# A hybrid decoder trunk on eight cores: the MLP rate beside the state-only pass of the mixer, 1.009 to 0.72

### What is the reference?

```python
for l in range(DEPTH):
    h = rms_norm(x, attn_norm[l])
    mix, nk, nv, ns = mixer(h, k_bufs[l], v_bufs[l], states[l], pos0, n_prefix_valid,
                            w_in[l], att_sinks[l], lower_bounds[l], hgrn_out_norm[l])
    x = x + jnp.einsum('ble,ed->bld', mix, w_o[l])
    h = rms_norm(x, mlp_norm[l])
    u = jnp.square(jax.nn.relu(jnp.einsum('bld,df->blf', h, w_up[l])))
    x = x + jnp.einsum('blf,fd->bld', u, w_down[l])
return rms_norm(x, final_norm), ...
# the recurrence inside the mixer, per chunk:
S_new = exp(b_last) * S + einsum('bhsd,bhse->bhde', k * exp(b_last - b), v)
```

### What was edited?

One constant of `plan()`, the rate of MLP work per mixer step while the mixer is in a K tile, goes from 1.009 to 0.72. The other rates stay.

```diff
     rate_part = {0: 0.585, 1: 0.638, 3: 0.688, 4: 0.462}
-    rate_k, rate_s, rate_f = 1.009, 1.769, 2.061
+    rate_k, rate_s, rate_f = 0.72, 1.769, 2.061
```

### What does the profiler show before the change?

One profiled execution on the slowest core, in us unless ns is written; L12 is line 12 of the kernel. 1 busy time (PEld: TensorE's weight loads), 2 busy tenths in 40 slices (PEclk: granted clock), 3 DMA queues, 4 the chain that ended last, 5 costly groups with the idle time before them and its releaser, 6 DMA issues.

```text
span 2764.5 us, 53313 instructions; the slowest of 8 cores (2743.2 to 2764.5 us)
## 1 busy us (share of the span) xinstructions
PE 2472.7 (89%) x15968; PEld 1426.3 (52%) x16249; DVE 1518.7 (55%) x3176; ACT 1331.5 (48%) x3322; POOL 844.0 (31%) x1288
## 2 busy tenths in 40 slices
PE   2658899999999999999999999989898789999898
PEld 1325566565555555555555555545454445555454
DVE  0324466555555567555666555455465445567556
ACT  1535555555655533455555534444356655543312
POOL 2423322333333310334443312323344454320000
PEclk9879999999999999999999999989999989999999
DMA  8967637579667886689969662273235322245622
GB/s 141 143 103 151 188 136 187 150 191 198 135 140 138 210 211 212 159 208 189 168 150 215 169 225 91 72 222 108 87 108 174 107 85 85 61 119 163 202 95 96
DMA packets 268404, 414.15 MB, mean 150 GB/s; under 512 B 73200, under 2 KB 189088, under 8 KB 258336
## 3 DMA queue, kind: packets, MB, share of 16 engines
q1 hardware_dynamic: 170160, 334.44, 37.2%
q0 software_dynamic: 97968, 76.29, 22.8%
HBM read 405.04 MB, written 143.65 MB: 198 GB/s over the span
## 4 chain that ended last, share of the span: by engine, by line
PE 67%; ACT 9%; issue 7%; DMA 7%; DVE 5%; POOL 4%; ACTq 0%; SPq 0%; DVEq 0%; POOLq 0%
PE MB L1197 18%; PE MB L1205 17%; PE FB L977 14%; PE BB L1110 5%; DMA w_in_sb<-w_in 2%; PE FB L998 1%; PE FB L1022 1%; PE BB L982 1%; POOL ft L1839 1%; ACT uT L1450 1%; PE FB L1024 1%; PE BB L1078 1%; PE FB L1029 1%; PE MB L1007 1%; DMA hTm<-hp 1%
## 5 line engine op out<-in xcount | busy, mean ns | idle before, releaser
L1197 PE MATMUL MB<-hTm,wu 128*128 128x384 bf16 (+4 forms) x4608 | 711.5, 300 | 47.3 <-DMA hTm<-hp 39.5
L1205 PE MATMUL MB<-wd,uT 128*128 128x512 bf16 (+1 forms) x2716 | 701.7, 383 | 32.6 <-DVE xacc L1689 10.1
L1689 DVE SCALAR_TENSOR_TENSOR xacc<-MB,r2t,xacc 128x512 f32<-128x512 f32 (+1 forms) x720 | 531.3, 745 | 143.9 <-PE MB L1205 133.0
L977 PE MATMUL FB<-w_in_sb,hT 128*128 128x512 bf16 (+1 forms) x2433 | 554.3, 370 | 54.7 <-DMA w_in_sb<-w_in 41.3
L1682 DVE TENSOR_TENSOR uT<-uT 128x384 bf16<-128x384 bf16 (+4 forms) x576 | 263.1, 459 | 598.6 <-ACT uT L1450 596.3
L1197 PEld LDWEIGHTS MB<-hTm,wu 128*128 128x128 bf16 x4608 | 424.1, 99 | 276.2 <-issue 70.9
L1450 ACT ACTIVATE uT<-MB 128x384 bf16<-128x384 f32 (+4 forms) x576 | 245.1, 427 | 515.4 <-PE MB L1197 513.2
L1205 PEld LDWEIGHTS MB<-wd,uT 128*128 128x128 bf16 (+1 forms) x2880 | 269.0, 100 | 289.6 <-issue 49.3
L977 PEld LDWEIGHTS FB<-w_in_sb,hT 128*128 128x128 bf16 x2504 | 243.7, 99 | 301.7 <-issue 77.0
L1230 ACT ACTIVATE ft<-FB,sstat 128x512 f32<-128x512 f32 x135 | 92.8, 687 | 243.7 <-PE FB L977 238.7
L1110 PE MATMUL BB<-w_o_sb,tq 128*128 128x512 bf16 x695 | 168.9, 385 | 5.1 <-ACT tq L1375 2.8
(11 more groups left out here) (210 smaller groups left out, 3474.9 us busy)
## 6 DMA issues: line engine op xcount, KB each, us to landing
wu<-w_ub SPq DMA_DIRECT2D x136, 512.0 KB, 5.0
wd<-w_db SPq DMA_DIRECT2D x68, 1024.0 KB, 6.2
X<-x SPq DMA_DIRECT2D x53, 512.0 KB, 5.1
xp<-X SPq DMA_DIRECT2D x45, 512.0 KB, 4.6
xacc<-xp SPq DMA_DIRECT2D x43, 512.0 KB, 6.1
w_ub<-w_up POOLq DMA_DIRECT2D x40, 512.0 KB, 15.4
w_db<-w_dn POOLq DMA_DIRECT2D x20, 1024.0 KB, 23.5
x<-xacc SPq DMA_DIRECT2D x32, 512.0 KB, 4.8
```

The lines of the kernel that those rows point to most:

```text
L977: ins = e.matmul(FB[fb % 2][:, 0:c1 - c0], lhsT=hT[:, kc, :], rhs=w_in_sb[:, kc, c0:c1], start=(kc == 0), stop=(kc == 7))
L1197: ins = e.matmul(MB[m % 3][:, 0:ntok], lhsT=wu[:, kc, f0:f0 + 128], rhs=hTm[:, kc, s['c0']:s['c0'] + ntok], start=(kc == 0), stop=(kc == 7))
L1205: ins = e.matmul(MB[m % 3][0:np_, :], lhsT=uT[s['ui']][:, fc, s['off']:s['off'] + np_], rhs=wd[:, fc, half * 512:(half + 1) * 512], start= ...
L1689: e.scalar_tensor_tensor(out=xh, in0=MB[m % 3][0:np_, :], scalar=r2t[0:np_, t['g']:t['g'] + 1], in1=xh, op0=ALU.mult, op1=ALU.add).then_in ...
```

### What were the times without the change?

| | |
|---|---|
| median of 3 runs | 2774.18 us (2768.82 to 2793.97) |
| profiled execution, span of the slowest core | 2764.5 us (cores 2743.2 to 2764.5) |
| PE matmul busy | 2472.7 us, 89% |
| DVE busy | 1518.7 us, 55% |
| ACT busy | 1331.5 us, 48% |
| POOL busy | 844.0 us, 31% |
| chain that ended last | PE 67%, ACT 9%, issue 7%, DMA 7%, DVE 5%, POOL 4% |

### What happened to the run time?

Change in run time: +1.0%.

The changed kernel takes 2805.54 us in the median (2804.22 us at the least); the kernel before took 2777.21 us in the same session. The ratio is 1.0105, 95% interval 1.0068 to 1.0142: slower by about 29 us, where 2756 us had been forecast. Medians are over all executions, but ratios leave out those in which the cores of a die showed a lower granted clock and took longer. The profiled execution spans 2803.8 us on its slowest core, 2764.5 before. TensorE is 2506.8 us busy (2472.7 before), the other engines as before, and the DMA moves the same 414.15 MB.

A forecast was written before the change was run, and what follows sets the result against it. The prediction took TensorE's own work to bound the kernel almost everywhere. Hole filled -26, lower clock avoided -5, pass waits +10 and late loads +3 sum to -18 us: 2756 us, range 2733 to 2784 us.

The forecast's parts named there:

- the hole exists and is caused by the MLP running out: Early in the last part, 2100 to 2250 us, TensorE idles 35 us because the middle part's MLP has run out.
- the pass gives back only 10 us of what leaves it: In the state-only pass, some 59 us of MLP leave; doubled or tripled waits for POOL's kd cost 10 us.
- filling the hole returns 31 us: Early in the last part, 26 us of idle time come back, plus about 5 us from matmuls off the lower clock.
- Late loads, some 3 us: The last part's first tiles need the middle part's later stored output: one or two late loads, some 3 us.
- The strongest way to the other side: Delayed second middle group blocks the mixer at the last part's seventh tile; latency-bound pass loses 30 us, giving about 2795 us.

### Why was the prediction wrong?

The change takes MLP blocks away from the state-only pass of the mixer so that they fill a stretch early in the last part in which TensorE had idled. The forecast was 2756 us, 18 us faster; the kernel took 2805.5 us, 28 us slower than the 2777.2 us beside it (29 by the ratio). The main cause: the state-only pass is held by the chain of its own tiles. 50 us of MLP left it and it became 4.5 us shorter, and the same 50 us cost 35.2 us where they went.

**That the hole exists and is caused by the MLP running out: right.** Before, TensorE idled 35 us from 2100 to 2250 us at a granted clock of 0.84 to 0.93; after, it is busy 97.8 of the 100 us from 2100 to 2200.

**That the pass gives back only 10 us of what leaves it: the step that failed, and the main cause.** It was priced by letting one wait, that of the state update for kd from GpSimd, grow two- or threefold, as if TensorE were the bound and the waits a remainder. That wait did grow so, from 6.6 to 17.7 us on one core; the wait of the decay matmul for ScalarE, which had no term, grew from 4.4 to 27.0. The pass has a floor: each of its tiles runs through a chain over TensorE, ScalarE, GpSimd and VectorE, and the next tile's chain begins behind the end of the first. One plain turn takes 14.0 us on the trace: 9.4 us from the projection KP3 to the decay matmul KM, 4.4 us on to the state update KU, and the next KP3 right behind it. The kernel before stood at 15.1 us a tile, just 1.1 us above that. About 50 us of MLP left by the planned durations of the blocks (59 had been forecast), and the pass went from 319.0 to 314.5 us. TensorE's waits at KM and KU rose from 11 to 44.7 us on one core, and the granted clock over the pass fell from 0.97 to 0.94. Two runs show the floor. At a rate of 0.36, with 64 us less MLP still, the pass took 323.6 us, not shorter but longer, and a turn in which no matmul ran at the lower clock took 14.0 us. With one 1.27 us GpSimd operation moved out of the chain at the same rate of 0.72 the spacing fell from 14.0 to 12.6 us, the pass to 282.0 us and the ratio to before from 1.0105 to 1.0024; at the old rate the same edit shortened the pass by 14.2 us and not 32.5, and the time by 9 us and not 22. In a third run, with the next tile's KP3 issued ahead of KU, the wait at the chain's end was gone, the one at its middle grew from 27.0 to 32.3 us, and the time moved by no more than the noise.

The floor does not explain all: down to 14.0 us a turn, twenty turns could still have given back 22 us, and 4.5 came. The lower clock, told below, took some 6 us of the difference, by an estimate from the turns; the rest stays open.

**That filling the hole returns 31 us: about half of it came, a second term mis-sized.** 50 us of blocks cost 35.2 us behind the pass, so 15 us came back. Read from the output transposes, the first six tiles of the last part follow each other by 46.0, 45.2, 40.4, 34.7 and 33.7 us before and by 49.8, 44.7, 43.3, 63.8 and 33.7 us after (medians of the cores). The third and fourth took 32 us of additional blocks in for 2.4 us more: that is the hole being filled. The second took 3.8 us more for the same blocks. The fifth took 19 us of blocks and cost 29.1 us; the end of the middle part's MLP now falls there. On core 1 TensorE waited 14.8 us for VectorE in that tile, from 2200 to 2266 us; VectorE itself waited 11.2 us there for stores of xacc, the MLP's accumulator. With the load of the seventh tile asked for earlier, the fifth tile's time fell from 63.8 to 56.8 us. How much of the rest is that burst of stores and how much the lower clock behind it (0.81 from 2250 to 2300 us) was not tried apart.

**Late loads, some 3 us: about right.** The first transposes of the seventh tile waited 3.8 us on core 1. With the load asked for as soon as it could be, this wait went, the trace was 5.8 us shorter behind the pass, and the timed ratio did not change measurably (1.0100 beside 1.0105).

**The strongest way to the other side: half right.** It named both the pass being bound by its tiles in flight, with 30 us, and a blocked mixer, and gave 2795 us. The first happened, and more of it (some 45 us not given back). The second did not: in the static order the seventh tile's input is loaded just in time and the mixer is never blocked. With 30 us in place of 10 the forecast's own sum gives 2776 us, so the other 19 of the 2795 would have been the blocked mixer; that its 2795 us lies near the measured 2805.5 is in part luck. With both terms at their measured size the sum is -4.5 + 35.2 = +31 us, against 28 to 29 measured.

The lower clock made it worse. In the changed pass the down matmuls took 393 ns in place of 385 and the up matmuls 333 in place of 319. Two of the twenty turns took 18.6 and 17.8 us; on the one core that kept the full clock in each, they took 15.4 and 14.7. These two differences make the 6 us. The Trainium skill, TensorE: Matmul & The Clock Gate, Part 1, says that "the default state is throttled, and activity releases the throttle". This case's traces agree: as TensorE's busy share of the pass fell from 93% over 83% to 76%, the granted clock fell from 0.97 over 0.94 to 0.80.

### What carries over to other kernels?

Before work is moved out of a stretch that looks full, measure what the stretch would take without it: follow one tile from its first step to the same step of the next one across all engines. If that turn is nearly as long as the present spacing (14.0 against 15.1 us here), the moved work was running almost for nothing, and it costs its price wherever it goes (35.2 of 50 us here). Small waits in such a stretch are then no remainder but the tip of a floor. Shortening the chain first lets the stretch give back more: with one operation out of it, the same move gave back 22.8 us in place of 4.5. It still didn't pay here, for the 50 us cost 37.7 behind the pass. So look also at where the ends of groups, with their stores and loads, will fall after the move.

### What did the runs show of the hardware?

A lower clock lengthens a chain that runs through TensorE, and so a stretch with little work in it. With a rate of 0.36 the granted clock over the pass was 0.80 (0.94 at 0.72), the median of KU's matmuls was 311 ns in place of 218, and the spacing rose from 14.0 to 15.6 us although less work was issued. The same turn took 14.0 us on a core with the clock at 1.00 and 15.6 us on another at 0.78. With 64 us of matmuls taken out, the pass became 9 us longer.
